# A chunked delta-rule recurrence: its 32-wide triangular inversion carries N X, with one product a level

## The diff under test

A level now makes one product. What is kept between levels is the product C = N X itself (`carry`), and `joint` is the identity with the masked entries of C's transpose. C times `joint` is the next level's C. The first C is N alone: GpSimd adds the two 32-wide halves of the masked scores (`fold`). After the fourth product VectorE copies only the entries within 16-wide blocks into a buffer that holds the identity (`kept`), and the fifth product makes the inverse from it. The eight products of `joints` and `inverses` become five of `carried`. VectorE makes a transpose and a masked copy at each level, and one transpose of the inverse. The four masked copies `pairs` are gone. The key slot, which lay in a different place for each half of the partitions and took two multiplications on VectorE, is written by one; the second copy of the other slot is made by GpSimd (`again`). GpSimd also takes over the clearing of a buffer, and the masks are stored once, not eight times side by side. The orders of all engines are new: for example TensorE's loop now goes from one step further back, and the side products stand one by one in it.

```diff
-        def joints(self, s, bank, x, done):
-                    last = nc.tensor.matmul(bank[rows, i, :], near[s % 3][e][rows, c, p, :], x[rows, i, :], start=True, stop=True)
-        def inverses(self, j, bank, y, done):
-                    last = nc.tensor.matmul(bank[rows, i, :], joint[j][rows, i, :], y[rows, i, :], start=True, stop=True)
+        def carried(self, s, j):
+            pe = self.eng
+            wait(pe, f"joint{j}", s + 1)
+            wait(pe, f"carry{j}", s + 1)
...
+                    last = nc.tensor.matmul(level_ps[j][rows, i, :], joint[j][rows, i, :], carry[j][rows, i, :], start=True, stop=True)
+            last.then_inc(S[f"carried_mm{j}"], 1)
...
+        def carry(self, s, j):
             act = self.eng
+            wait(act, f"turned{j}", s + 1)
+            wait(act, f"carried_mm{j}", s)
+            nc.scalar.activation(carry[j][:], level_ps[j - 1], ACT.Copy).then_inc(S[f"carry{j}"], 1)
...
-            for e, slot in enumerate((K_AGAIN, K)):
-                rows = rows_of(e)
-                last = nc.vector.tensor_tensor(bk[s % 2][rows, :, :, slot, :], chunks(seg(rk, slice(T_K, T_K + PAIRS), s))[rows],
-                                               chunks(g_e[:])[rows], ALU.mult)
+            nc.vector.tensor_tensor(bk[s % 2][:, :, :, K, :], chunks(seg(rk, slice(T_K, T_K + PAIRS), s)), chunks(g_e[:]),
+                                    ALU.mult).then_inc(S["added"], 1)
...
-            for g in range(4):
-                here = near[s % 3][g // 2][quarter(g), :, :, g % 2 * HALF:(g % 2 + 1) * HALF]
-                last = nc.vector.copy_predicated(pairs[quarter(g)], keep.m_level[0][quarter(g)], here.rearrange("p c u t -> p (c u) t"))
...
+            earlier, by = SPREAD_BEFORE[j]
+            wait(dve, f"joint{earlier}", min(s + by, STEPS))
+            nc.vector.transpose(flat(turned[:]), flat(level_ps[j - 1] if j else carry[0][:])).then_inc(S[f"turned{j}"], 1)
+            wait(dve, f"turned{j}", s + 1)
+            wait(dve, f"carried_mm{j}", s)
+            nc.vector.copy_predicated(joint[j][:].rearrange("p i (b t) -> p i b t", b=2),
+                                      on_groups(keep.m_level[j]).rearrange("p i (b t) -> p i b t", b=2),
+                                      turned[:, :, None, :].broadcast_to([P, GROUPS, 2, HALF])).then_inc(S[f"joint{j}"], 1)
+        def kept(self, s):
...
+            nc.vector.copy_predicated(carry[4][:], on_groups(keep.m_kept), high_ps[:, 0]).then_inc(S["carry4"], 1)
...
+        def again(self, s):
...
+            nc.gpsimd.tensor_copy(bk[s % 2][:, :, :, B_AGAIN, :], bk[s % 2][:, :, :, B, :]).then_inc(S["again"], 1)
+        def fold(self, s):
...
+            for e in range(2):
+                rows = rows_of(e)
+                wait(pool, f"near{e}", s + 1)
+                part = near[s % 3][e][rows].rearrange("p c u t -> p (c u) t")
+                self.link(nc.gpsimd.tensor_tensor(carry[0][rows], part[:, :, 0:HALF], part[:, :, HALF:CHUNK], ALU.add))
+            pool.sem_inc(S["carry0"], 1)
```

The new order of TensorE around a step (v is the loop's counter):

```diff
-            for v in range(-5, STEPS):
+            for v in range(-4, STEPS + 1):
...
+                if on(v - 1):
+                    t.ends(v - 1, 0)
                 if on(v + 1):
+                    t.carried(v + 1, 0)
+                if on(v + 2):
+                    t.values(v + 2)
...
+                if on(v - 1):
+                    t.from_state(v - 1, 1)
                 if on(v):
+                    t.carried(v, 4)
+                if on(v - 1):
+                    t.solve(v - 1, 1)
...
+                if on(v + 1):
+                    t.carried(v + 1, 1)
```

More of the change, by code:

```diff
@@ L116, in spread @@
             rows = slice(at, at + n)
-            self.link(self.nc.gpsimd.tensor_copy(dst[rows], self.work[rows, None, rows].broadcast_to([n, GROUPS, n])))
+            self.link(self.nc.gpsimd.tensor_copy(dst[rows], self.work[rows, rows]))
     def near(self):
@@ L138, in level, with kept @@
         self.spread(self.keep.m_level[j], CHUNK)
-    def pairs(self):
+    def kept(self):
         keep, work, link = self.keep, self.work, self.link
-        cut_pairs = work[:].rearrange("p (n two) -> p n two", two=2)
+        half = HALF // 2
+        blocks = work[:].rearrange("p (n h) -> p n h", h=half)
         link(self.nc.gpsimd.memset(work[:], 1.0))
[L144 to L147, removed]
+        self.cut(work[:], -1, [[1, P]], -1)
+        self.cut(blocks, 0, [[-half, P // half], [0, half]], 1)
+        self.cut(blocks, half - 1, [[half, P // half], [0, half]], -1)
+        self.spread(keep.m_kept, HALF)
         link(self.nc.gpsimd.memset(keep.left[:], 0.0))
@@ L521, in _ @@
                     masks.near()
-                if 5 <= j <= 8:
-                    masks.level(j - 4)
+                if 5 <= j <= 9:
+                    masks.level(j - 5)
                 if j == 9:
-                    masks.pairs()
+                    masks.kept()
                 if j == 10:
@@ L742, in gates @@
             wait(pe, "wda", s + 1)
+            wait(pe, "decays", s)
+            wait(pe, "rates", s)
             wait(pe, "vals", 2 * (s - AHEAD + 1))
@@ L772, in seen @@
             wait(pe, "edges", 2 * (s + 1))
+            wait(pe, "tok", 2 * (s + 1))
             self.products(reads[s % 2], s, "seen_mm")
@@ L800, in values @@
             last.then_inc(S["vals_mm"], 1)
-        def joints(self, s, bank, x, done):
+        def carried(self, s, j):
+            pe = self.eng
+            wait(pe, f"joint{j}", s + 1)
+            wait(pe, f"carry{j}", s + 1)
+            if j == 0:
+                wait(pe, "carry3", s)
+            if j == 3:
+                wait(pe, "full", s)
+                if s == 0:
+                    wait(pe, "ql", 1)
             for p, c in both:
@@ L836, in low_y2 @@
[L836 to L854, removed]
@@ L1304, in totals, with clear @@
             nc.gpsimd.tensor_copy(total[s % 4][:], grown[s % 2][:, :, CHUNK:CHUNK + 1]).then_inc(S["totals"], 1)
+        def again(self, s):
+            pool = self.eng
+            wait(pool, "removed", s + 1)
+            wait(pool, "tok_mm", s - 1)
+            nc.gpsimd.tensor_copy(bk[s % 2][:, :, :, B_AGAIN, :], bk[s % 2][:, :, :, B, :]).then_inc(S["again"], 1)
+        def fold(self, s):
+            pool = self.eng
+            wait(pool, "carried_mm0", s)
+            wait(pool, "totals", s)
+            wait(pool, "back", sum(reverse for _, reverse in STREAMS[:s + 2]))
+            wait(pool, "key_gates", min(s + 2, STEPS))
+            for e in range(2):
[4 more added lines that the diff above has]
+            pool.sem_inc(S["carry0"], 1)
+        def clear(self):
+            pool = self.eng
+            wait(pool, "side_mm", len(SIDE))
+            nc.gpsimd.memset(seen_all[:], 0.0).then_inc(S["seen_clear"], 1)
         def backward(self, s):
@@ L1340, in _ @@
                 if on(v + 2):
-                    t.low_y1(v + 2)
+                    t.scores(v + 2)
                 if on(v):
-                    t.solve(v, 1)
+                    t.corner(v)
+                if v == -2:
+                    t.side(5)
+                if v == -3:
+                    t.side(1)
+                if v == -1:
+                    t.side(9)
+                if on(v + 1):
+                    t.carried(v + 1, 2)
+                if on(v):
+                    t.full(v)
@@ L1344, in _ @@
+                if v == -1:
+                    t.side(10)
+                if on(v):
+                    t.from_state(v, 0)
+                if on(v + 4):
+                    t.gates(v + 4)
+                if v == -2:
+                    t.side(6)
+                if on(v):
+                    t.solve(v, 0)
+                if on(v + 1):
+                    t.carried(v + 1, 3)
+                if v == -3:
+                    t.side(2)
                 if on(v + 2):
                     t.tokens(v + 2)
+                if on(v):
+                    t.from_values(v, 1)
@@ new lines, in _ @@
+                if v == -4:
+                    t.side(0)
+                if v == -2:
+                    t.side(7)
+        @block_of_engines.scalar
+        def _(act):
+            t = Scalar(act)
+            for v in range(-5, STEPS + 1):
+                if on(v + 4):
+                    t.decays(v + 4)
+                if on(v):
+                    t.solved(v, 0)
+                if on(v + 4):
+                    t.rates(v + 4)
+                if on(v - 1) and emits(v - 1):
+                    t.y(v - 1, 1)
+                if on(v) and emits(v):
+                    t.y(v, 0)
+                if on(v + 2):
+                    t.tokens(v + 2)
+                if on(v + 4):
+                    t.logs(v + 4)
+                if on(v):
+                    t.sums(v, 1)
+                if on(v + 2):
+                    t.carry(v + 2, 1)
@@ L1359, in _ @@
-                if on(v + 2):
-                    t.low_y2(v + 2)
-                if on(v + 1):
```

(74 more changed lines are left out.)

308 lines of the change are left out of this document (62 added, 246 removed).

## What the kernel has to compute

```python
def step(S, inp):
    r_t, w_t, k_t, v_t, kk_t, a_t = inp
    s_kk = jnp.einsum('bhvk,bhk->bhv', S, kk_t)
    S = S * w_t[:, :, None, :] - s_kk[..., None] * (kk_t * a_t)[:, :, None, :] + v_t[..., None] * k_t[:, :, None, :]
    y = jnp.einsum('bhvk,bhk->bhv', S, r_t) if emit else None
    return S, y
```

## The kernel as it stood

| what | value |
|---|---|
| median of 3 runs | 804.45 us (803.1 to 889.68) |
| profiled execution, its time and span, slowest core | 803.8 us |
| spans of the 8 cores | 787.5 to 803.8 us |
| TensorE busy over the span | 741.5 us (92%) |
| VectorE busy over the span | 389.4 us (48%) |
| ScalarE busy over the span | 283.4 us (35%) |
| GpSimd busy over the span | 100.2 us (12%) |

### Profiler output for the unedited kernel

How to read it: one execution, slowest core, us unless ns; L and a number is a source line. 1 busy time by engine, 2 the same in 40 slices (tenths; PEclk the granted TensorE clock), 3 DMA queues, 4 the chain that set the end, 5 groups by cost and what they waited for, 6 DMA issues and landing times. The chain is left out here.

```text
span 803.8 us, 21681 instructions; the slowest of 8 cores (787.5 to 803.8 us)
## 1 busy us (share of the span) xinstructions
PE 741.5 (92%) x9512; PEld 599.4 (75%) x9512; DVE 389.4 (48%) x644; ACT 283.4 (35%) x604; POOL 100.2 (12%) x167
## 2 busy tenths in 40 slices
PE   3699999999996799999999999997999999989996
PEld 2567687777885689999999899886544467679842
DVE  3666323766014447887888768611370033423231
ACT  5533111223002345666666654422323144500101
POOL 1000244223204110111011101000204000000000
PEclk9679999999997578999999979955799999999999
DMA  8970311000214400000000300001489260029550
GB/s 253 331 215 1 118 35 53 27 27 27 72 60 129 160 2 3 3 5 4 4 4 4 135 2 4 4 2 60 174 233 341 88 278 2 0 71 337 201 204 26
DMA packets 16865, 74.37 MB, mean 93 GB/s; under 512 B 1890, under 2 KB 2274, under 8 KB 14468
## 3 DMA queue, kind: packets, MB, share of 16 engines
q1 hardware_dynamic: 16436, 71.51, 26.4%
q10 hardware_dynamic: 336, 1.47, 0.5%
HBM read 70.98 MB, written 2.00 MB: 91 GB/s over the span
## 5 line engine op out<-in xcount | busy, mean ns | idle before, releaser
L295 PE MATMUL front_banks<-h_hi,in_hi 128*128 128x512 f32 (+1 forms) x288 | 74.5, 367 | 1.9 <-ACT h_hi L555 1.2
L295 PE MATMUL front_banks<-h_hi,in_lo 128*128 128x512 f32 (+1 forms) x288 | 72.7, 361 | 0.0
L295 PE MATMUL front_banks<-h_lo,in_hi 128*128 128x512 f32 (+1 forms) x288 | 71.1, 359 | 0.0
L295 PEld LDWEIGHTS front_banks<-h_hi,in_hi 128*128 128x128 f32 x288 | 48.7, 191 | 13.5 <-ACT h_hi L555 3.3
L295 PEld LDWEIGHTS front_banks<-h_hi,in_lo 128*128 128x128 f32 x288 | 48.5, 191 | 8.7
L295 PEld LDWEIGHTS front_banks<-h_lo,in_hi 128*128 128x128 f32 x288 | 47.7, 188 | 8.8 <-issue 0.6
L450 DVE COPY rk<-front_banks 128x1280 f32<-128x1280 f32 x10 | 14.9, 1492 | 74.9 <-PE front_banks L295 74.9
L501 POOL TENSOR_TENSOR in_lo<-in_raw,in_hi 128x1024 fp32r<-128x1024 f32 x10 | 23.9, 2389 | 167.0 <-ACT in_hi L544 167.0
L1982 PE MATMUL gb_ps<-h_own,rk 128*128 128x128 f32 (+1 forms) x352 | 39.7, 275 | 1.1 <-PEq L2144 1.1
L1982 PEld LDWEIGHTS gb_ps<-h_own,rk 128*128 128x128 f32 x352 | 39.5, 191 | 1.4 <-issue 1.4
L972 ACT ACTIVATE th<-aside_ps,half_bias 128x128 f32<-128x128 f32 x104 | 29.7, 374 | 30.4 <-PE aside_ps L747 29.4
(11 more groups left out here) (305 smaller groups left out, 1507.1 us busy)
## 6 DMA issues: line engine op xcount, KB each, us to landing
rk<-w_in_dram SPq DMA_DIRECT2D x22, 512.0 KB, 6.3
in_raw<-w_in_dram SPq DMA_DIRECT2D x14, 512.0 KB, 4.1
rk<-w_merge_dram SPq DMA_DIRECT2D x3, 2048.0 KB, 10.0
gate_raw<-w_merge_dram SPq DMA_DIRECT2D x3, 2048.0 KB, 10.7
br_w<-w_merge_dram SPq DMA_DIRECT2D x6, 1024.0 KB, 14.2
x_in<-x_dram SPq DMA_DIRECT2D x10, 512.0 KB, 11.1
kk<-wm_dram SPq DMA_DIRECT2D x4, 1024.0 KB, 13.1
po_w<-w_out_dram SPq DMA_DIRECT2D x1, 4096.0 KB, 13.9
```

The lines of the kernel that those rows point to most:

```text
L295: last = nc.tensor.matmul(in_ps[unit_of(j) % 2][:, a:e], w[:, j % 2, k * P:(k + 1) * P], h[:, k, a:e], start=start, stop=stop)
```

## Measured

Faster: a run takes 5.8% less time than it did.

The changed kernel takes 759.12 us (median of 6 runs, 751.45 to 871.24) against 803.88 us for the kernel before (median of 6, 797.78 to 889.68): a ratio of 0.9419, 95% interval 0.9343 to 0.9494. That is faster by 5.8%, some 45 us, where 774 us had been forecast. The profiled execution took 759.03 us, and its slowest core spans 757.3 us.

A forecast was written before the change was run, and what follows sets the result against it. The prediction took TensorE to bound the recurrence: 804.45 us less 30 us for shorter steps made 774 us, with 3 to 5 us of waits about covered by microseconds given back at the end. The range was 758 to 793 us.

The forecast's parts named there:

- TensorE sets the pace amid the recurrence: Amid the recurrence: TensorE is busy for all 18.10 us of a stretch and sets the step of 18.06 us.
- Three products of 1.01 us make a step of 15.0 us: Amid the recurrence: three of eight 32-wide products go, 3.0 us a step, so a new step takes about 15.0 us.
- 3 to 5 us aside for waits on other engines: In the recurrence: a transpose and masked copy in a row on VectorE lose a few tenths of a microsecond a step.
- 30 us for ten steps: In the recurrence: about ten of the 13 steps run saturated, and 3.0 us less for each makes 30 us.
- VectorE's work falls from 14.6 to about 13.8 us a step: VectorE in a step: 14.60 - 2.40 + 1.61, about 13.8 us, which leaves some 1.2 us a step.
- The end gives back some microseconds, which about covers the waits: Last two steps, at half clock: three products fewer at about 2 us each about cover the 3 to 5 us lost.
- Slower at 19.5 us a step: Recurrence: VectorE and the fold's detour put waits into every level, TensorE's clock falls; kernel about 822 us; chance 0.06 for slower.
- chance of 0.78 for faster: Whole kernel: chance 0.78 for faster by over 2%, beside 0.16 for within 2% and 0.06 for slower by over 2%.

## Review

### Why the prediction was right in direction and too small

**Main cause.** The kernel gained 45 us (803.88 to 759.12 us) because three 32-wide products a step are gone, and because new orders of the engines let TensorE use that time and spend less of the start and the end at half clock. Neither is enough alone. The recurrence takes 300.3 us on the median core before and 250.6 us after. With only the products cut, in the old orders, it took 284.2 us; with the new orders and the first three products made twice, so eight again, 284.4 us. Each alone gives 16 us; together they give 50, so some 18 us come only from the two together.

**"TensorE sets the pace amid the recurrence" was right.** It is busy for 15.00 of 15.00 us after the change as it was for 18.10 of 18.10 before. With GpSimd's fold (its addition of two halves of a matrix) cut to an eighth, VectorE waited 0.59 us for TensorE and the first four steps stayed at 15.73 us. In the next three a loop of VectorE's and GpSimd's work took over by a little: 15.8 to 15.9 us, and 15.73 with the small fold.

**"Three products of 1.01 us make a step of 15.0 us" was 0.7 us too low.** The products were sized nearly right: made again in the new orders they cost 2.89 us a step. The term for the new orders was missed. With eight products they need 18.62 us a step where the old ones need 18.05, and TensorE doesn't pause in either. By the rows of the traces most of this is one product, made twice a step, that reads one half of the partitions and writes the other. Between two products that stay in one half it cost 0.10 us; in the new orders it stands beside other shapes and costs 0.61 and 0.42 us. The prediction did set 3 to 5 us aside for waits on other engines, a few tenths a step; the 0.7 us a step came from TensorE itself. The first nine steps gave 24.4 us, where 30 us for ten steps had been forecast.

**"VectorE's work falls from 14.6 to about 13.8 us a step" was wrong.** It is busy for 14.15 of 15.00 us, 14.8 us a step. In such a step about 1.0 us is contention that no count of operations shows: masked copies with both inputs in SBUF that run beside GpSimd's work take 0.96, 1.10 and 0.84 us instead of 0.74, 0.74 and 0.43. The Trainium skill, SBUF — State Buffer, section "Who interferes with whom", says that a VectorE instruction with two SBUF inputs contends with a GpSimd instruction that reads SBUF, and one with at most one doesn't. The trace agrees: the old `joint` copy read its data from PSUM and took 720 to 732 ns, and the new one reads `turned` in SBUF and takes 808 ns in the mean; with the fold cut to an eighth, the copies beside it fell from 1.10 to 0.74 and from 0.84 to 0.45 us. This cost only 0.1 to 0.2 us in three of the steps, as TensorE's limit lies close by; it uses up the room, though. With one of the five products cut down to an eighth the shortest steps only fell to 15.62 us.

**"The end gives back some microseconds, which about covers the waits", with nothing for the start, is the step that failed.** The start and the end gave 27 us of the 50: the start fell from 62.0 to 49.6 us and the end from 68.2 to 53.5. The prediction priced only missing products in the end, put the start at nothing, and took the clock for given, from the rows of one core at half clock (two of the eight cores were at the lower level for only 12.4 us of the end). The clock moved. In the start TensorE was at the lower level (1.2 GHz) for 23.9 us before and 8.5 after, in the end for 33.7 and 7.9 us (medians of the cores). At half clock TensorE got through about half the matmuls (220 in 15 us, against 427 at full clock), so these are worth up to 7.7 and 12.9 us. In the start the cause is shown: with TensorE's side products (eleven small products that wait for weights from memory) put back into blocks of four, the only edit, it took 60.5 us again, with 27.3 us at the lower level. With the side products spread and eight 32-wide products it took 56.0 us, so the three products are worth the other 6.4 us there. Spreading the side products in the old kernel gave only 3.3 us: its second gate product then waited 5.62 us for ScalarE, whose old order prepares the input some 4.5 us later than the new one. So in the old kernel the spread would need at least ScalarE's new order with it; no run changed that order alone.

**The end stays open in part.** A core of the changed kernel that keeps its full clock throughout takes 51.2 us for it, and one with eight products in the new orders 55.8, so the three products are worth some 4.6 us and the rest of the 14.7 us is by its size mostly the clock. What holds the clock up isn't known. With eight products in the new orders the median core had 3.3 us at the lower level, with the small fold 1.4, and 33.7 in the kernel before, which speaks for the orders. But with one of the five products cut down to an eighth, in the same orders, it had 38.4 us, and the end took 65.4. The pauses don't tell them apart either: 7.9 to 8.3 us in sum before, 8.4 to 8.9 us after, 9.2 to 10.3 with the one product cut down. And single cores of the changed kernel still fall: the slowest had 45.7 us at the lower level there, while two others had none. So part of the gain hangs on a clock that differs from core to core and from run to run. Which piece of the order matters for it wasn't tried.

**"Slower at 19.5 us a step" did not come.** A wait in every level, from VectorE and the fold's detour, was the way to the other side. The new orders hide it. How much the orders matter for that shows in the old ones: with five products they stayed at 16.5 us a step, with TensorE waiting for VectorE twice a step.

The 774 us were 15 us too high. The 759.12 us lie at the lower edge of the range of 758 to 793; counted from the 804.45 us that the forecast started from, the ratio of 0.9419 gives 757.7 us, just outside. The chance of 0.78 for faster went to the right side. That 774 us came so near is luck in part: the steps gave 6 us less than the sum had, and the start and the end, for which it had next to nothing, gave 27.

### What to carry to other kernels

Where an engine is full, price work taken from it, but price its order too: here the same products took 18.05 or 18.62 us a step, by the rows mostly because of where one product stands, which its neighbours can overlap or not, and cutting products in an order made for the old chain gave a third of the gain. Treat the filling and draining of a pipeline as a stretch of its own, with its granted clock: side products in blocks, with waits of 1 to 4 us for their weights, cost 11 us there, and some 9 of them were work at half clock (18.8 us more at the lower level). Before moving an operand of a VectorE instruction from PSUM to SBUF, look at what GpSimd reads at that time.

### What the runs showed of the hardware that was not expected

- A 32-wide product of 16 matmuls (64 x 64 tiles) holds TensorE for 0.93 us before a group of its own tile shape and 1.05 us before another shape; a 64-wide one 0.49 and 0.62 us. A 64-wide one that reads one half of the partitions and writes the other cost 0.10 us between two products that stay in one half, its matmuls going in among theirs.
- VectorE's masked copy of 128x512 elements with source and mask in SBUF takes 0.74 us alone and 1.10 us beside a GpSimd addition of 0.72 us, and one of 128x256 goes from 0.43 to 0.84 us. GpSimd slows as well: its `g_e` operation took 453 ns amid the recurrence before and 743 ns after the change; which of VectorE's instructions beside it does that wasn't tried.
- In the end of the recurrence the granted clock differs between cores that run the same instructions with like pauses: from 0 to 45.7 us at the lower level among the 8 cores of one execution.
